# Head means of squared queries and keys: one float32 product against two rounded passes, in an encoder block on one core

## The diff under test

The mean becomes two fp32r passes. ScalarE first rounds the constant matrix once (`mean_r`); for each unit it squares as before and then copies the square into a rounded high part; VectorE subtracts to get the remainder; TensorE multiplies both with the rounded matrix, into the same bank. The rounded buffers lie over the place of `vs`, the staging of the values, so that the first copy also waits for the last store from there. The first four units get banks 0 to 3, where all units had alternated between banks 0 and 1; for the units ahead of the loop the mean of a unit comes after four of the eight parts of the next projection, where it had come after two.

```diff
+        def unit_bank(n):
+            return bank[n - TT if TT <= n < TT + 4 else n % 2]
...
@@ ScalarE: qk_square
-                act.activation(qk_t[:, 0, :], bank[n % 2][:, :], ACT.Square).then_inc(qk_sq, 1)
+                act.activation(qk_t[:, 0, :], unit_bank(n)[:, :], ACT.Square).then_inc(qk_sq, 1)
+                act.wait_ge(qk_sq, n - FIRST_QK + 1)
+                if n == FIRST_QK:
+                    act.wait_ge(v_stored[0], 32 * 4)
+                act.activation(sq_split[:, 0, :], qk_t[:, 0, :], ACT.Copy).then_inc(qk_sq_hi, 1)
...
@@ ScalarE, once, ahead of the units
+            act.wait_ge(mean_load, 16)
+            act.activation(mean_r[:, :], head_mean, ACT.Copy).then_inc(mean_ready, 1)
...
@@ VectorE
+            def square_lo(n):
+                dve.wait_ge(qk_sq_hi, n - FIRST_QK + 1)
+                dve.tensor_tensor(sq_split[:, 1, :], qk_t[:, 0, :], sq_split[:, 0, :].bitcast(F32),
+                                  ALU.subtract).then_inc(qk_sq_lo, 1)
...
             for n in range(FIRST_QK, BEFORE - 2):
+                square_lo(n)
                 qk_product(n)
                 qk_lo(n)
+            square_lo(BEFORE - 2)
...
                     if s + 2 < STEPS:
                         mask_scores(s + 2, g)
+                if s in STEP_UNIT:
+                    square_lo(STEP_UNIT[s])
                 if s + 2 < STEPS:
                     normalise_probs(s + 2, 0)
...
@@ TensorE: projection
-                    pe.wait_ge(*freed(n - 4 if n < TT + 2 else n - 2))
-                b = bank[n % 2]
+                    pe.wait_ge(*freed(n - 4 if n < TT + 6 else n - 2))
+                b = unit_bank(n)
...
@@ TensorE: qk_average
-                pe.wait_ge(qk_sq, n - FIRST_QK + 1)
+                pe.wait_ge(qk_sq_lo, n - FIRST_QK + 1)
                 if n == FIRST_QK:
                     pe.wait_ge(mean_load, 16)
+                    pe.wait_ge(mean_ready, 1)
...
-                pe.matmul(bank[7][:, :], head_mean, qk_t[:, 0, :], start=True, stop=True).then_inc(qk_mean, 1)
+                pe.matmul(bank[7][:, :], mean_r[:, :], sq_split[:, 0, :], start=True, stop=False)
+                pe.matmul(bank[7][:, :], mean_r[:, :], sq_split[:, 1, :], start=False, stop=True).then_inc(qk_mean, 1)
...
@@ TensorE, ahead of the loop
             for n in range(FIRST_QK + 1, BEFORE - 1):
-                projection(n, range(2))
+                projection(n, range(4))
                 qk_average(n - 1)
-                projection(n, range(2, KT))
+                projection(n, range(4, KT))
```

More of the change, by code:

```diff
@@ L238, in hybrid_block @@
         vs = nc.alloc_sbuf_tensor_at("vs", [P, 2, 2, HALF], F32, offset=end_attention)
+        sq_split = nc.alloc_sbuf_tensor_at("sq_split", [P, 2, HALF], F32R, offset=end_attention)
+        mean_r = nc.alloc_sbuf_tensor_at("mean_r", [P, P], F32R, offset=end_attention + 8192)
         x_tok = nc.alloc_sbuf_tensor_at("x_tok", [P, TT, D], F32, offset=work)
@@ L411, in hybrid_block @@
         na_back = nc.alloc_sbuf_tensor_at("na_back", [P, PAIRS, S], F32, offset=work + TT * 512 * 4)
-        assert max(end_attention + 8192, end_hgrn, end_mlp) <= int(nc.sbuf_usable_end), (
+        assert max(end_attention + 8192 + 512, end_hgrn, end_mlp) <= int(nc.sbuf_usable_end), (
             end_attention, end_hgrn, end_mlp, int(nc.sbuf_usable_end))
@@ L445, in hybrid_block @@
         qk_sq = sem("qk_sq")
+        qk_sq_hi = sem("qk_sq_hi")
+        qk_sq_lo = sem("qk_sq_lo")
+        mean_ready = sem("mean_ready")
         qk_mean = sem("qk_mean")
@@ L1455, in qk_product @@
                     dve.wait_ge(qk_ready, qk_count(n - 1))
-                dve.scalar_tensor_tensor(qk_t[:, 2, :], bank[n % 2][:, :], qk_w[:, c:c + 1], qk_t[:, 1, :],
+                dve.scalar_tensor_tensor(qk_t[:, 2, :], unit_bank(n)[:, :], qk_w[:, c:c + 1], qk_t[:, 1, :],
                                          ALU.mult, ALU.mult).then_inc(dve_freed, 1)
```

## What the kernel has to compute

```python
def _rmsnorm(x, w):
    xf = x.astype(jnp.float32)
    y = xf * lax.rsqrt(jnp.mean(xf * xf, axis=-1, keepdims=True) + RMS_EPS)
    return (y * w.astype(jnp.float32)).astype(x.dtype)

t = _rmsnorm(t.reshape(B, S, NA_HEADS, NA_HEAD_DIM).astype(jnp.float32), w)   # q and k, each head of 64
...
s = jnp.einsum('bhnqd,bhrnkd->bhnqrk', q_r, k_r) * scale
...
p = jax.nn.softmax(s, axis=(-2, -1))
```

## Baseline

| | |
|---|---|
| time, median of 3 | 1303.59 us |
| time of the profiled execution | 1303.37 us |
| its span in the profile | 1301.4 us |
| TensorE matmul busy | 1280.7 us (98%) |
| VectorE busy | 833.3 us (64%) |
| ScalarE busy | 583.8 us (45%) |
| GpSimd busy | 475.3 us (37%) |
| 150 to 190 us (steps of the attention): TensorE, VectorE, ScalarE busy | 38.99, 28.30, 26.30 of 40 us |
| matmuls of the means | 32 records for 16 means, first at 69.9, last at 218.7 us |

### Its profile

The page is one execution under the profiler, slowest core; times in us unless marked ns, Lnnn a source line. Parts: engine busy times, 40 slices in busy tenths (PEclk is TensorE's granted clock), DMA queues, the critical chain, the costliest instruction groups (busy, mean ns, idle before and its releaser), DMA issues.

```text
span 1301.4 us, 17646 instructions
## 1 busy us (share of the span) xinstructions
PE 1280.7 (98%) x6432; PEld 1076.5 (83%) x6432; DVE 833.3 (64%) x1260; ACT 583.8 (45%) x1049; POOL 475.3 (37%) x259
## 2 busy tenths in 40 slices
PE   7999999999999999999999999999999999999998
PEld 6878788998888888878888788888888888888887
DVE  3637666541758585957477645545545888888885
ACT  6346666445444453340245653544553433432341
POOL 3341212025040504054234554544543444544452
PEclk9999999999999999999999999999999999999999
DMA  7341232222010101052411644444459463443433
GB/s 246 130 126 49 80 100 85 83 66 82 1 50 1 50 17 49 1 206 91 140 65 33 233 147 154 151 140 154 157 203 366 156 242 97 172 139 110 155 90 144
DMA packets 134468, 154.92 MB, mean 119 GB/s; under 512 B 11376, under 2 KB 89584, under 8 KB 134384
## 3 DMA queue, kind: packets, MB, share of 16 engines
q1 hardware_dynamic: 131216, 147.04, 35.1%
q10 hardware_dynamic: 3168, 6.75, 1.4%
HBM read 109.72 MB, written 44.04 MB: 118 GB/s over the span
## 4 chain that ended last, share of the span: by engine, by line
PE 90%; DVE 4%; ACT 2%; issue 1%; DMA 1%; POOL 1%; SPq 1%; ACTq 0%; DVEq 0%
PE bank L2296 8%; PE bank L2299 8%; PE bank L2300 8%; PE bank L2265 7%; PE bank L2268 7%; PE bank L2269 7%; PE bank L2009 6%; PE bank L2013 6%; PE bank L2012 6%; PE bank L2095 5%; PE bank L2222 2%; PE bank L2226 2%; PE bank L2225 2%; PE bank L1907 1%; PE bank L2000 1%
## 5 line engine op out<-in xcount | busy, mean ns | idle before, releaser
L861 POOL TENSOR_TENSOR w_hi<-stage,one_col 128x1024 fp32r<-128x1024 f32 x32 | 61.3, 1917 | 418.7 <-DVE scores L1576 178.1
L919 POOL TENSOR_TENSOR a_split<-a_raw,a_split 128x1024 fp32r<-128x1024 f32 x56 | 148.0, 2660 | 166.1 <-ACT a_split L1192 166.1
L2265 PE MATMUL bank<-set,w_hi 128*128 128x512 f32 x448 | 177.9, 397 | 0.4 <-DVE s L1803 0.2
L2268 PE MATMUL bank<-set,w_hi 128*128 128x512 f32 x448 | 176.0, 393 | 0.0
L2269 PE MATMUL bank<-set,w_lo 128*128 128x512 f32 x448 | 175.9, 393 | 0.0
L2296 PE MATMUL bank<-w_hi,a_split 128*128 128x512 f32 x448 | 174.6, 390 | 0.2
L2299 PE MATMUL bank<-w_lo,a_split 128*128 128x512 f32 x448 | 174.3, 389 | 0.0
L2300 PE MATMUL bank<-w_hi,a_split 128*128 128x512 f32 x448 | 174.3, 389 | 0.0
L2009 PE MATMUL bank<-uT_hi,w_hi 128*128 128x512 f32 x384 | 160.1, 417 | 0.6 <-DVE h_gate L1446 0.6
L2013 PE MATMUL bank<-uT_hi,w_lo 128*128 128x512 f32 x384 | 150.4, 392 | 0.0
L2012 PE MATMUL bank<-uT_lo,w_hi 128*128 128x512 f32 x384 | 149.7, 390 | 0.0
(11 more groups left out here) (222 smaller groups left out, 2740.5 us busy)
## 6 DMA issues: line engine op xcount, KB each, us to landing
a_raw<-a_dram SPq DMA_DIRECT2D x56, 512.0 KB, 3.7
a_dram<-abuf SPq DMA_DIRECT2D x111, 256.0 KB, 2.1
stage<-in_w_in SPq DMA_DIRECT2D x29, 512.0 KB, 4.2
raw<-in_w_down SPq DMA_DIRECT2D x10, 1024.0 KB, 8.3
stage<-in_w_up SPq DMA_DIRECT2D x16, 512.0 KB, 5.2
raw_b<-in_w_up SPq DMA_DIRECT2D x16, 512.0 KB, 5.7
x_tok<-in_x SPq DMA_DIRECT2D x8, 512.0 KB, 8.7
v_dram<-vs ACTq DMA_DIRECT2D x16, 256.0 KB, 2.3
```

What stands on the lines that cost most here:

```text
L919: pool.tensor_tensor(split_of(m, 1), a_raw[:, m % 4, :, :], split_of(m, 0).bitcast(F32), ALU.subtract).then_inc(b_lo, 1)
L2265: first = pe.matmul(dst, w[0], u[0], start=k == 0 and p in (1, 5, 6, 7), stop=False, skip_group_check=True)
L2268: pe.matmul(dst, w[0], u[1], start=False, stop=False, skip_group_check=True)
```

## A guess before measuring

The prediction took TensorE, busy 98% of the span, to set the pace, with loop steps partly paced by VectorE. Gains of 2.0 - 0.7 + 2.0 = 3.3 us gave 1300.3 us, range 1296.0 to 1305.0.

## On the chip

The edit hardly moved the run time (+0.38%).

The kernel with the change takes 1308.49 us (median of 10 runs, 1305.56 to 1316.88), the kernel before 1304.59 us (median of 10, 1301.69 to 1305.59): the ratio is 1.0038, with a 95% interval of 1.0026 to 1.0051. It is slower by about 3.9 us. The profiled execution after took 1308.94 us, with a span of 1307.1 us.

What follows compares the result with a forecast made beforehand.

Steps and rivals of the forecast that it cites:

- each mean gives back 2 x 0.20 = 0.40 us of TensorE: All sixteen means: fp32r passes of 391 ns replace float32 records of 591 ns, 6.4 us in all if TensorE sets the pace.
- Ahead of the loop five units have room for it: two more parts of a projection come before the mean: Five units ahead of the loop: added ScalarE and VectorE work fits, so 5 x 0.40 = 2.0 us is gained.
- the 1.3 us by themselves: Between a square and its mean: added copy, about 0.60 us on ScalarE, and subtraction, about 0.69 us on VectorE.
- The gain of 1.3 us that the prediction counted here: Ahead of the loop: 2.0 us gained over five units, less about 0.7 us at the first mean.
- less about 0.7 us at the first mean, whose copy must also wait for a store of values: First mean, ahead of the loop: a loss of about 0.7 us, its copy also waiting for a store of values.
- I give about half the steps their full gain, 5 x 0.40 = 2.0 us, and none to the others: Eleven loop steps: some paced partly by VectorE, where less TensorE work only lengthens a wait; 2.0 us gained in all.
- 0.6 us a step is 6.6 us, less 1.3 us ahead of the loop, and the time is about 1309 us: All eleven loop steps: copy delays the last exponential or mean awaits its remainder; chance of slower by over 0.3% was 0.11.

## Review

### Why the prediction was wrong

The prediction was 1300.3 us, a little faster; the kernel became 1308.49 us, slower by 3.9 us.

The main cause: ahead of the attention loop the copy on ScalarE and the subtraction on VectorE lengthen the way from one mean to the next, and TensorE waits for them. Its waits before the first five means are 6.38 us after the change and 0.94 us before, and the fifth mean comes 4.46 us later after the first square (30.59 against 26.13 us). With float32 products put back for those five means alone the kernel took 1305.15 us, 1.0003 times the kernel before; with float32 put back in the loop alone it kept the whole loss (1309.24 us, 1.0039 times). With all the instructions of the change kept and only their order altered, it took 1305.08 us, 1.0001 times: there the next unit was squared and split ahead of the present unit's rounding, and each mean followed the whole next projection in place of half of it.

The 5.44 us of added wait less the 1.6 us that four shorter means free make 3.8 of the 4.46 us; the rest, 0.6 us, is in no wait that the profile lists.

Point by point:

- "each mean gives back 2 x 0.20 = 0.40 us of TensorE": right. Two records of 591 ns became two of 392 ns, and where nothing waits a unit passes in 5.94 us in place of 6.34 us.
- "Ahead of the loop five units have room for it: two more parts of a projection come before the mean": this is the step that failed. Two more parts (eighths of a projection) are worth 6 x 0.23 = 1.4 us, and three things were overlooked.
  - At the first mean there was no room: TensorE already waited 0.94 us there. After the change it waits 2.02 us.
  - At the second and third mean the extra parts don't help, because the work from one mean to the next is a ring that starts anew at each mean: root 0.69 + 0.63 us, product 0.75, high part of a query 1.74, its remainder on VectorE 1.77 (longer than the next square and its copy on ScalarE, 0.60 + 0.63), subtraction 0.69, the mean and the hand-overs the rest, 7.34 us in the trace. Before the change the next mean had to wait for the square alone, which began 0.9 to 1.2 us before that mean, and TensorE's 6.34 us a unit set the pace. The waits are 1.11 and 1.16 us. The rows for that sum were in the trace of the kernel before; the prediction looked at the 1.3 us by themselves.
  - The fifth mean got no extra parts: it stands in the loop, after a quarter of the next projection, as before. Its wait is 2.09 us, most of it GpSimd's (below).

  The gain of 1.3 us that the prediction counted here (2.0 less 0.7) became a loss of 4.46 us.
- "less about 0.7 us at the first mean, whose copy must also wait for a store of values": wrong in its reason. The copy began 0.03 us after its square, so the store held nothing up. TensorE's 2.02 us at that mean are the last 0.20 us of the copy, 0.52 us for which no row shows a reason, and a subtraction that took 1.25 us beside GpSimd, in place of 0.69.
- A term that was missing: GpSimd. Its split of a weight tile was placed where VectorE had nothing to do, 4.13 us long. The change put a subtraction there, which took 2.06 us in place of 0.69, and TensorE waited 2.09 us at the fifth mean. With that split moved behind the first bias the subtraction took 0.69 us and the wait was 0.72 us; the fifth mean came 1.16 us earlier, and 1.37 us sooner after the fourth, though the times (1.0032 against 1.0038) can't resolve so little.
- "I give about half the steps their full gain, 5 x 0.40 = 2.0 us, and none to the others": the mechanism held, the size did not. Of the ten intervals from the sixth mean on, three shrank by 0.34 to 0.39 us, six changed by up to 0.13 us (one from 12.69 to 12.64 us, where TensorE's wait for a score bank grew from 0.36 to 0.72 us), and one grew by 0.86 us. In that one VectorE had worked almost without a pause before the change from the last mask to the query product; its subtraction, 0.69 us, and its wait of 0.50 us for the copy pushed that product from 3.4 to 4.6 us after the last mask, and the next masks with it. In all, the eleven intervals from the fifth mean on gave 0.26 us where 2.0 had been counted.
- "0.6 us a step is 6.6 us, less 1.3 us ahead of the loop, and the time is about 1309 us", its strongest way to the other side: the time was near by luck, the place was wrong. Of those ten intervals only one lost more than 0.13 us; the loss came from ahead of the loop, where this sum still counts a gain.

The Trainium skill's page "Trainium Kernel Development and Optimization", section "Performance Expectations", calls matmul busy time a bad metric for how close a kernel is to roofline, because matmuls are pipelined; the trace agrees. TensorE is busy 98% of the span in both kernels, records of 392 ns start 0.23 us apart, and the 98% said nothing of which stretch could use a shorter mean.

### What to carry to other kernels

Before a product is moved from a busy engine to cheaper passes that other engines must prepare, add up the whole ring from one such product to the next, each engine's own order in it, and compare it with the pace of the busy engine; a few parts of other work put in front hide latency once, not the length of a ring. If the ring is the longer, try the order: what prepares the next product goes ahead of what finishes the present one. Here that, with each product moved behind a whole projection, took the loss away. And look at what has been placed in an idle slot of the engine that gets the new work, here GpSimd's weight splits.

### What the runs showed of the hardware

In these rows a VectorE instruction with two operands in SBUF and a GpSimd instruction on SBUF do not run side by side: the one that starts second ends late by about what was left of the other. The subtraction that starts 0.37 us after GpSimd's 1.89 us takes 2.06 us in place of 0.69 and ends 0.54 us after it; where the subtraction began 0.05 us before GpSimd's instruction, it took its 0.69 us and GpSimd's took 2.40 us in place of 1.89. With the order altered, the first bias, three VectorE instructions of 1.22 us together, took 3.24 us beside a GpSimd instruction of 2.38 us that had started 0.23 us earlier. The Trainium skill's page "SBUF — State Buffer", section "SBUF: two separate sides", says of these two engines that the shared pair of ports is an exclusive lock, held for a whole instruction by whichever starts first; these rows agree.

One part of the distance between the two profiles need not be of the change. Before the output projection TensorE waits without a releaser in the profile, for 0.90 us in the profile before and 2.63 us after; in the profile with float32 ahead of the loop, whose time is that of the kernel before, the wait is 2.68 us, and in the one with the order altered 1.3 us. After the wait of 2.63 us the granted clock averaged 0.83 of the 2.4 GHz level from 580 to 590 us, with four products for the last head's means taking 3.25 us, against 1.72 us in the profile before, where the clock stayed at that level. In the view by stretches, the last three columns of the row after are the clock, the DMA share and GB/s:

```profile
580.00:590.00 10.00, 8.02 (x24) 5.18 (x25) 4.88 (x7) 7.50 (x12) 4.25 (x2) 0.83 0.95 372
```

Runs of the kernel before also have a mean granted clock between 0.996 and 1.000, so such stretches may belong to the spread of the times of all these kernels. What TensorE waits for there stays open.
